# Latent heads placed last among the softmax heads, and the dilated branches mixed between them

## The chip, the cores and the metric

The kernel runs on one core of one Trainium2 chip. The metric is the device time of one execution in microseconds (us); less is better. TensorE (PE) does the matrix products, VectorE (DVE) and ScalarE (ACT) the elementwise work, GpSimd (POOL) some small work and the gathers; SyncE (SP) issues the loads of the weights.

## The reference

A first block of two layers on 256 tokens of width 1024, and then a second block of six sublayers. A layer of the first block is attention, a layer norm, a mixture of 16 experts and a layer norm. Only attention is touched. It has sixteen output heads of four kinds:

- four stick-breaking heads,
- four forgetting heads: causal softmax with a decay,
- four latent heads (MLA): causal softmax, with queries and keys of 64 + 32 = 96 features,
- four dilated heads. Each has three branches (window and dilation 128 and 1, 512 and 4, 2048 and 16), and each branch is a softmax of its own with its own projection, so there are 12 of these softmax heads with 64 features. With row maximum m and sum den, a branch has lse = m + log(den). The three outputs are added with the weights softmax(lse) over the branches, for every token and head.

```
outs.append(einsum('bhqn,bqnhd->bhqd', p / den, vb)); lses.append(m + log(den))
mix = softmax(stack(lses), axis=0)
o_dil = sum(mix * stack(outs), axis=0)
```

The sixteen head outputs are normalised (root mean square over the 64 features, with a gain) and multiplied by w_out. The second block needs modulation rows, c_act @ ada_w + ada_b, which depend on no token; the kernel computes them during attention.

## The kernel before, in words

Every engine has its own instruction stream, written by hand, and the streams meet at counting semaphores. The tally object `t` holds the counts, so `t.act_step.at(2)` is "two more steps of ScalarE than at the start of this part". One loop over the two layers is compiled once. The tokens are two tiles of 128.

**Weights and the ring.** SP loads every weight as a piece of 1 MB into `ring`, which has three slots, in one fixed order. A slot is free again when `raw_used` says so. A piece of w_in or w_out is split before TensorE multiplies it: ScalarE casts it to a high part (`split_scalar`, L420), VectorE subtracts that to get the low part (`split_vector`, L427) and gives the slot back in that instruction. A product is then three matmuls (L449 to L451). A piece of ada_w, 36 in a layer, is used unsplit by TensorE in eight matmuls (`ada_tensor`, L885), and the last of them gives the slot back. Pieces 0 to 27 are used before and during the softmax heads, then in the load order come the first two pieces of w_out, then pieces 28 to 35, then the rest of w_out. VectorE adds each finished group of rows to `rows` (`ada_vector`, L898), and TensorE can't start the next group before that.

**The twenty softmax heads**, numbers 0 to 19, are run by `softmax_heads_tensor`, `_scalar` and `_vector` in the order of `head_list`: forgetting 0 to 3, latent 4 to 7, dilated 8 to 19 (`DIL0 = NH - 12`). For one head i:

- scores: TensorE, L1640, for two heads at a time. With 64 features the two heads of a pair lie in rows 0 to 63 and 64 to 127 of the array; a latent head takes rows 0 to 95.
- mask: VectorE scales and masks the scores (L1709) and finds the row maxima (L1713), kept negated in `nmax`.
- exponentials: ScalarE, L1687, two activations with the sums in `den`.
- turn: TensorE transposes the probabilities (L1659), and ScalarE moves them out of PSUM (L1695, "move").
- output: TensorE, L1543 to L1545.
- use: VectorE takes 1/den (L1719) and multiplies the output by it (L1721).

The orders in the loop are written out. TensorE: scores of a later pair (even i), turn(i+1), the modulation pieces that `ADA_AT_HEAD` gives to head i, output(i). ScalarE: exponentials(i+1), move(i). VectorE: mask(i+2), use(i), and behind head 12 the addition of row group 2. Output(i) needs use(i-1).

**Behind the heads** (`attention_finish_*`). VectorE: two splits for w_out; the mix (L1786 to L1810); addition of row group 3 (L898), which needs pieces 28 to 31; sums of squares of the heads (L1815) and their mean (L1818); the multiplication by the inverse root (L1822); addition of group 4; the low parts of the turned heads (L643). ScalarE: two casts; logarithm of the sums (L1762); exponential for the weights (L1765); squares (L1767); the inverse root (L670, L672); the high parts (L631). TensorE: waits for both splits, does pieces 28 to 35, waits for VectorE's last step (the multiplication at L1822), then turns the heads (L618) and multiplies by w_out. A table load (ACT_TABLE_LOAD) is what ScalarE runs to change from exponentials to logarithms or back; the compiler puts it in, and it carries the line of the activation that needs it.

Of the kernel before, what the change touches and what calls it, by code (L numbers as in the profile page):

```python
# [158 lines left out]
def build(nc, A, out):  # L159
# [19 lines left out]
    with ctx:  # L179
# [1422 lines left out]
        def head_list():  # L1602
# [5 lines left out]
            for h in range(4):  # L1608
                out.append(dict(q=20 + h, k=24 + h, base=0, n=96, scale=96 ** -0.5, mask=0, forget=None,
                                v=lambda tt, h=h: kv[:, tt, h * P + 64:(h + 1) * P],  # L1610
                                out=heads_out[:, :, 8 + h, :]))
            for n in range(12):
# [3 lines left out]
                                out=dil_out[:, n // 4, :, n % 4, :]))  # L1616
            return out

        HEADS = head_list()
        NH = len(HEADS)  # L1620
        logits = lambda i: heads[:, i % 2, :]
# [59 lines left out]
        def softmax_heads_scalar(act, t):  # L1681
# [16 lines left out]
            for i in range(NH):  # L1698
                if i + 1 < NH:
                    exponentials(i + 1)  # L1700
                move(i)
            t.add(head=NH)

        def softmax_heads_vector(dve, t, l):
# [22 lines left out]
            for i in range(NH):  # L1727
                if i + 2 < NH:
                    mask(i + 2)
                use(i)  # L1730
                if i == 12:
                    ada_vector(dve, t, l, 2)
            t.add(head=NH)
# [3 lines left out]
        lse3 = lse[:, 0:3, :].rearrange("p b (h t) -> p b h t", t=NT)  # L1737
        DIL0 = NH - 12
# [17 lines left out]
        def attention_finish_scalar(act, t, l):  # L1756
# [4 lines left out]
            act.drain()  # L1761
            nc.scalar.activation(lse[:, 0:3, :].rearrange("p b n -> p (b n)"),  # L1762
                                 den[:, DIL0:NH, :].rearrange("p h t -> p (h t)"), ACT.Ln).then_inc(act_did, 1)
            act.wait_ge(dve_did, t.dve_step.at(1))
            nc.scalar.activation(lse[:, 0:3, :], lse[:, 0:3, :], ACT.Exp).then_inc(act_did, 1)  # L1765
            act.wait_ge(dve_did, t.dve_step.at(3))
            nc.scalar.activation(temp[:, 0:2048], wide[:, 0:2048], ACT.Square).then_inc(act_did, 1)  # L1767
            t.add(act_step=3, dve_step=4)
# [9 lines left out]
        def attention_finish_vector(dve, t, l):  # L1778
            m, total = lse[:, 3, :], lse[:, 4, :]
# [4 lines left out]
            dve.wait_ge(act_did, t.act_step.at(1))  # L1784
            nm = nmax[:, DIL0:NH, :].rearrange("p (b h) t -> p b (h t)", b=3)
            nc.vector.tensor_tensor(lse[:, 0:3, :], lse[:, 0:3, :], nm, ALU.subtract)  # L1786
            dve.drain()
            nc.vector.tensor_tensor(m, lse[:, 0, :], lse[:, 1, :], ALU.max)
            dve.drain()
            nc.vector.tensor_tensor(m, m, lse[:, 2, :], ALU.max)  # L1790
            dve.drain()
# [990 lines left out]
```

## Time and profile before

| | us |
|---|---|
| median of 3 runs (lowest, highest) | 2860.41 (2859.42, 2861.47) |
| the profiled execution's own time | 2854.96 |
| its span in the profile | 2853.2 |
| TensorE busy (matmul) | 2368.1, 83% of the span |
| VectorE busy | 1214.0, 43% |
| ScalarE busy | 840.6, 29% |
| mean granted TensorE clock | 0.88 |

The span is the time from the first to the last instruction in the profile. The profiled execution lies 5.45 us below the median of the runs. The granted clock is a share of the full 2.4 GHz; 0.50 is 1.2 GHz. In a row of the timeline the first number is the start in us from the start of the span, the second the duration of the group, `xN` the number of instructions, and the bracket the engine's idle time before it and what ended it. A row of several instructions covers the time from the first start to the last end. The start of a row with PE is that of a matmul; PEld is its weight load.

### The profile page before, as it was taken

To read this page: it belongs to the slowest core of one execution; us is meant where nothing else is said; L and a number is where in the kernel's file an instruction comes from. 1 tells how busy PE (TensorE), PEld (TensorE's weight loads), DVE (VectorE), ACT (ScalarE), POOL (GpSimd) and SP (SyncE) were. 2 spreads that over 40 slices of the span, in tenths; PEclk is the share of its full clock that TensorE was granted. 3 is DMA by queue.
4 is the path that set the end of the run, shared out by engine and by line. 5 is a ranking of instruction groups with operands and counts; after the bars stand their busy time and mean duration, and the time that the engine had idled before them with its cause. 6 is when DMAs were issued, how large, how long until landed. Compare 5 with 4: busy or idle time off the path is not lost.

```text
span 2853.2 us, 30033 instructions
## 1 busy us (share of the span) xinstructions
PE 2368.1 (83%) x11306; PEld 1625.9 (57%) x11306; DVE 1214.0 (43%) x1664; ACT 840.6 (29%) x1039; POOL 136.9 (5%) x144
## 2 busy tenths in 40 slices
PE   6877689995968779995999765799799786868997
PEld 5643444434835343442787654588588576646786
DVE  3445430004445440003455533555555556554555
ACT  3324210002324210001333322433433333233333
POOL 4000011110000011110000000000000000000000
PEclk9978899997978789998999866899899898558999
DMA  8557349994565539995454420355355243002453
GB/s 195 182 203 260 143 197 417 413 377 147 161 242 200 211 143 419 417 417 196 155 183 147 132 75 30 103 179 178 103 185 173 97 147 106 30 0 89 162 189 105
DMA packets 216512, 535.51 MB, mean 188 GB/s; under 512 B 24226, under 2 KB 63954, under 8 KB 190912
## 3 DMA queue, kind: packets, MB, share of 16 engines
q1 hardware_dynamic: 193584, 507.74, 49.7%
q0 software_dynamic: 14880, 12.90, 1.9%
q10 hardware_dynamic: 7920, 13.18, 1.3%
q8 instruction: 78, 1.28, 0.2%
q14 instruction: 50, 0.41, 0.0%
HBM read 602.42 MB, written 13.11 MB: 216 GB/s over the span
## 4 chain that ended last, share of the span: by engine, by line
PE 73%; DVE 12%; DMA 4%; ACT 4%; DVEq 4%; issue 3%; ACTq 0%; POOL 0%; SPq 0%; POOLq 0%
PE ps L449 14%; PE ps L450 14%; PE ps L451 14%; PE ps L1121 8%; PE ps L1144 4%; PE ps L1157 3%; DVE w_lo L427 2%; PE ps L885 2%; DMA ring<-in_ada_w 2%; PE ps L1179 2%; ACT w_hi L420 1%; PE ps L2448 1%; PE ps L1106 1%; PE ps L1543 1%; DVE temp L2528 1%
## 5 line engine op out<-in xcount | busy, mean ns | idle before, releaser
L427 DVE TENSOR_TENSOR w_lo<-ring,w_hi 128x2048 fp32r<-128x2048 f32 (+4 forms) x232 | 502.1, 2169 | 599.5 <-ACT w_hi L420 598.7
L420 ACT CAST w_hi<-ring 128x2048 fp32r<-128x2048 f32 (+4 forms) x232 | 418.2, 1807 | 666.1 <-PE ps L451 660.5
L449 PE MATMUL ps<-w_hi,XTh 128*128 128x512 f32 (+5 forms) x1248 | 481.7, 386 | 20.3 <-DVE XTl L641 11.8
L450 PE MATMUL ps<-w_lo,XTh 128*128 128x512 f32 (+5 forms) x1248 | 477.5, 383 | 0.0
L451 PE MATMUL ps<-w_hi,XTl 128*128 128x512 f32 (+5 forms) x1248 | 477.1, 382 | 0.0
L449 PEld LDWEIGHTS ps<-w_hi,XTh 128*128 128x128 f32 x1248 | 242.2, 194 | 69.4 <-DVE XTl L641 10.8
L451 PEld LDWEIGHTS ps<-w_hi,XTl 128*128 128x128 f32 x1248 | 241.9, 194 | 45.3
L450 PEld LDWEIGHTS ps<-w_lo,XTh 128*128 128x128 f32 x1248 | 242.6, 194 | 43.1
L885 PE MATMUL ps<-ring,mid 128*32 128x512 f32 x576 | 102.7, 748 | 61.8 <-DMA ring<-in_ada_w 39.0
L449 PE MATMUL ps<-w_hi,hTh 128*128 128x512 f32 x352 | 140.5, 399 | 11.2 <-DVE hTl L830 10.4
L450 PE MATMUL ps<-w_lo,hTh 128*128 128x512 f32 x352 | 139.3, 396 | 0.0
L451 PE MATMUL ps<-w_hi,hTl 128*128 128x512 f32 x352 | 139.1, 395 | 0.0
L1300 DVE TENSOR_TENSOR feat<-feat,ps 128x256 f32<-128x256 f32 x32 | 13.5, 421 | 218.7 <-ACT feat L1226 218.7
L1121 PE MATMUL ps<-moe_w,proj 128*64 128x512 f32 x416 | 93.8, 594 | 4.4 <-DMA moe_w<-in_w 2.5
L618 PE MATMUL ps<-ident,Y 128*128 128x128 f32 x96 | 23.6, 426 | 80.1 <-DVEq L2144 60.8
L843 DVE SCALAR_TENSOR_TENSOR Y<-ps,Y 128x512 f32<-128x512 f32 x96 | 66.1, 689 | 51.6 <-PE ps L451 51.6
L1121 PE MATMUL ps<-moe_w,feat 128*64 128x512 f32 x384 | 86.3, 593 | 0.0
L1306 DVE COPY feat<-ps 128x256 f32<-128x256 f32 x32 | 13.6, 425 | 170.5 <-PE ps L1128 170.5
L449 PEld LDWEIGHTS ps<-w_hi,hTh 128*128 128x128 f32 x352 | 67.5, 192 | 27.7 <-DVE hTl L830 11.4
L885 PEld LDWEIGHTS ps<-ring,mid 128*32 128x32 f32 x576 | 16.5, 122 | 116.7 <-DMA ring<-in_ada_w 71.6
L1144 PE MATMUL ps<-moe_w,feat 128*64 128x512 f32 x352 | 79.6, 594 | 0.0
L449 PE MATMUL ps<-XTh,w_hi 128*128 128x256 f32 x192 | 58.1, 302 | 24.6 <-DVE w_lo L427 24.6
(444 smaller groups left out, 3328.7 us busy)
## 6 DMA issues: line engine op xcount, KB each, us to landing
moe_w<-in_w SPq DMA_DIRECT2D x144, 1024.0 KB, 10.2
ring<-in_ffn_w SPq DMA_DIRECT2D x128, 1024.0 KB, 5.1
ring<-in_ada_w SPq DMA_DIRECT2D x72, 1024.0 KB, 5.9
proj<-in_w SPq DMA_DIRECT2D x48, 1024.0 KB
ring<-in_w_in SPq DMA_DIRECT2D x32, 948.0 KB, 5.1
ring<-in_mb_w_in SPq DMA_DIRECT2D x20, 1024.0 KB, 5.2
ring<-in_ml_w_in SPq DMA_DIRECT2D x12, 1024.0 KB, 5.2
ring<-in_w_out SPq DMA_DIRECT2D x8, 1024.0 KB, 6.3
```

The source lines that it names most:

```text
L420: nc.scalar.copy(w_hi[:, i, 0:n], ring[:, j, 0:n]).then_inc(hi_ready, 1)
L427: nc.vector.tensor_tensor(w_lo[:, i, 0:n], ring[:, j, 0:n], w_hi[:, i, 0:n].bitcast(F32), ALU.subtract).then_inc(raw_used, 1)
L449: nc.tensor.matmul(out, sh, mh, start=start, stop=False)
L450: nc.tensor.matmul(out, sh, ml, start=False, stop=False)
L451: return nc.tensor.matmul(out, sl, mh, start=False, stop=stop)
L843: nc.vector.scalar_tensor_tensor(yy, ps[:, 6 + tt, :], weight(tt), yy, ALU.mult, ALU.add).then_inc(y_used, 1)
L885: done_ = nc.tensor.matmul(ps[32 * j:32 * j + 32, 7, :], c_wide[:, feature, at_column:at_column + 32], piece[:, q, :], start=start, stop=stop)
L1106: last = nc.tensor.matmul(ps[:, 2 + j % 2, 0:n], x[:, tt, j, :], pick[:, g % 2, tt, 0:n], start=(tt == 0 and x is Xh), stop=(tt == NT - 1 ...
L1121: last = nc.tensor.matmul(ps[64 * hf:64 * hf + 64, f % 2, :], columns[:, j, :], w[:, :, c:c + 256], start=(j == 0), stop=(j == KD - 1))
L1144: last = nc.tensor.matmul(ps[64 * nh:64 * nh + 64, 6 + f % 2, :], hT[:, q, hf * 64:(hf + 1) * 64], fixed_w[u % 4][:, hf, c:c + 512], start ...
L1157: last = nc.tensor.matmul(ps[64 * hf:64 * hf + 64, 2 + m, 0:256], columns[:, j, :], over_w[n % 3][:, at_:at_ + 256], start=(j == 0), stop= ...
L1179: last = nc.tensor.matmul(ps[64 * nh:64 * nh + 64, 5, :], hT[:, q, hf * 64:(hf + 1) * 64], over_w[n % 3][:, c:c + 512], start=(hf == 0 and ...
```

## The change

The latent heads move from places 4 to 7 to places 16 to 19, and the twelve branches come to 4 to 15 (`DIL0 = 4`, `DIL1 = 16`). The mix moves from the finish into the heads. ScalarE takes the logarithm behind the move of head 15 and the exponential of the weights behind the move of head 17. VectorE does `mix_weights` (four operations on 24 or 8 columns) behind the use of head 16 and `mix_branches` (four small operations and five on 512 columns) behind the use of head 18. In the finish the mix and a drain of ScalarE go; the square now waits for a step that VectorE signals right behind its two splits.

```
--- before.py
+++ after.py
@@ -1605,19 +1605,22 @@
                 out.append(dict(q=4 + h // 2, k=6 + h // 2, base=(h % 2) * HD, n=HD, scale=HD ** -0.5, mask=0,
                                 forget=h, v=lambda tt, h=h: proj[:, tt, FOX + 512 + h * HD:FOX + 512 + (h + 1) * HD],
                                 out=heads_out[:, :, 4 + h, :]))
-            for h in range(4):
-                out.append(dict(q=20 + h, k=24 + h, base=0, n=96, scale=96 ** -0.5, mask=0, forget=None,
-                                v=lambda tt, h=h: kv[:, tt, h * P + 64:(h + 1) * P],
-                                out=heads_out[:, :, 8 + h, :]))
             for n in range(12):
                 out.append(dict(q=8 + n // 2, k=14 + n // 2, base=(n % 2) * HD, n=HD, scale=HD ** -0.5,
                                 mask=1 + n // 4, forget=None,
                                 v=lambda tt, n=n: proj[:, tt, DIL + 1536 + n * HD:DIL + 1536 + (n + 1) * HD],
                                 out=dil_out[:, n // 4, :, n % 4, :]))
+            for h in range(4):
+                out.append(dict(q=20 + h, k=24 + h, base=0, n=96, scale=96 ** -0.5, mask=0, forget=None,
+                                v=lambda tt, h=h: kv[:, tt, h * P + 64:(h + 1) * P],
+                                out=heads_out[:, :, 8 + h, :]))
             return out
 
         HEADS = head_list()
         NH = len(HEADS)
+        DIL0 = 4
+        DIL1 = DIL0 + 12
+        lse3 = lse[:, 0:3, :].rearrange("p b (h t) -> p b h t", t=NT)
         logits = lambda i: heads[:, i % 2, :]
         probs = lambda i: heads[:, 2 + i % 2, :]
         probsT = lambda i: heads[:, 4 + i % 2, :]
@@ -1699,7 +1702,48 @@
                 if i + 1 < NH:
                     exponentials(i + 1)
                 move(i)
+                if i == DIL1 - 1:
+                    nc.scalar.activation(lse[:, 0:3, :].rearrange("p b n -> p (b n)"),
+                                         den[:, DIL0:DIL1, :].rearrange("p h t -> p (h t)"), ACT.Ln).then_inc(act_did, 1)
+                elif i == DIL1 + 1:
+                    act.wait_ge(dve_did, t.dve_step.at(1))
+                    nc.scalar.activation(lse[:, 0:3, :], lse[:, 0:3, :], ACT.Exp).then_inc(act_did, 1)
+            t.add(act_step=2, dve_step=2)
             t.add(head=NH)
+
+        def mix_weights(dve, t):
+
+            m = lse[:, 3, :]
+            dve.wait_ge(act_did, t.act_step.at(1))
+            nm = nmax[:, DIL0:DIL1, :].rearrange("p (b h) t -> p b (h t)", b=3)
+            nc.vector.tensor_tensor(lse[:, 0:3, :], lse[:, 0:3, :], nm, ALU.subtract)
+            dve.drain()
+            nc.vector.tensor_tensor(m, lse[:, 0, :], lse[:, 1, :], ALU.max)
+            dve.drain()
+            nc.vector.tensor_tensor(m, m, lse[:, 2, :], ALU.max)
+            dve.drain()
+            nc.vector.tensor_tensor(lse[:, 0:3, :], lse[:, 0:3, :], m.unsqueeze(1).to_broadcast([P, 3, 8]),
+                                    ALU.subtract).then_inc(dve_did, 1)
+
+        def mix_branches(dve, t):
+            total = lse[:, 4, :]
+            dve.wait_ge(act_did, t.act_step.at(2))
+            nc.vector.tensor_tensor(total, lse[:, 0, :], lse[:, 1, :], ALU.add)
+            dve.drain()
+            nc.vector.tensor_tensor(total, total, lse[:, 2, :], ALU.add)
+            dve.drain()
+            nc.vector.reciprocal(total, total)
+            dve.drain()
+            nc.vector.tensor_tensor(lse[:, 0:3, :], lse[:, 0:3, :], total.unsqueeze(1).to_broadcast([P, 3, 8]),
+                                    ALU.mult)
+            dve.drain().then_inc(dve_did, 1)
+            for b in range(3):
+                w = lse3[:, b, :, :].rearrange("p h t -> p t h").unsqueeze(3).to_broadcast([P, NT, 4, HD])
+                nc.vector.tensor_tensor(dil_out[:, b], dil_out[:, b], w, ALU.mult)
+            dve.drain()
+            nc.vector.tensor_tensor(dil_out[:, 0], dil_out[:, 0], dil_out[:, 1], ALU.add)
+            dve.drain()
+            nc.vector.tensor_tensor(heads_out[:, :, 12:16, :], dil_out[:, 0], dil_out[:, 2], ALU.add)
 
         def softmax_heads_vector(dve, t, l):
             def mask(i):
@@ -1730,12 +1774,15 @@
                 use(i)
                 if i == 12:
                     ada_vector(dve, t, l, 2)
+                if i == DIL1:
+                    mix_weights(dve, t)
+                elif i == DIL1 + 2:
+                    mix_branches(dve, t)
+            t.add(act_step=2, dve_step=2)
             t.add(head=NH)
 
 
         OUT = [512, 512]
-        lse3 = lse[:, 0:3, :].rearrange("p b (h t) -> p b h t", t=NT)
-        DIL0 = NH - 12
 
         def head_blocks(l):
             src = lambda b, tt: wide[:, tt * D + b * P:tt * D + (b + 1) * P]
@@ -1758,14 +1805,9 @@
             project_first(act, t, split_scalar, OUT)
             t.add(raw=ADA_PIECES - ADA_IN_HEADS, ada=5)
 
-            act.drain()
-            nc.scalar.activation(lse[:, 0:3, :].rearrange("p b n -> p (b n)"),
-                                 den[:, DIL0:NH, :].rearrange("p h t -> p (h t)"), ACT.Ln).then_inc(act_did, 1)
             act.wait_ge(dve_did, t.dve_step.at(1))
-            nc.scalar.activation(lse[:, 0:3, :], lse[:, 0:3, :], ACT.Exp).then_inc(act_did, 1)
-            act.wait_ge(dve_did, t.dve_step.at(3))
             nc.scalar.activation(temp[:, 0:2048], wide[:, 0:2048], ACT.Square).then_inc(act_did, 1)
-            t.add(act_step=3, dve_step=4)
+            t.add(act_step=1, dve_step=2)
             rsqrt_scalar(act, t, 32)
             t.add(dve_step=1)
             turn_scalar(act, t, head_blocks(l)[1])
@@ -1776,52 +1818,24 @@
             project_move(act, t, split_scalar, 0, OUT, take)
 
         def attention_finish_vector(dve, t, l):
-            m, total = lse[:, 3, :], lse[:, 4, :]
             t.add(raw=ADA_IN_HEADS)
             dve.wait_ge(raw_used, t.raw.at(RAW))
             project_first(dve, t, split_vector, OUT)
             t.add(raw=-ADA_IN_HEADS)
+            dve.drain().then_inc(dve_did, 1)
+
+            ada_vector(dve, t, l, 3)
             dve.wait_ge(act_did, t.act_step.at(1))
-            nm = nmax[:, DIL0:NH, :].rearrange("p (b h) t -> p b (h t)", b=3)
-            nc.vector.tensor_tensor(lse[:, 0:3, :], lse[:, 0:3, :], nm, ALU.subtract)
-            dve.drain()
-            nc.vector.tensor_tensor(m, lse[:, 0, :], lse[:, 1, :], ALU.max)
-            dve.drain()
-            nc.vector.tensor_tensor(m, m, lse[:, 2, :], ALU.max)
-            dve.drain()
-            nc.vector.tensor_tensor(lse[:, 0:3, :], lse[:, 0:3, :], m.unsqueeze(1).to_broadcast([P, 3, 8]),
-                                    ALU.subtract).then_inc(dve_did, 1)
-            dve.wait_ge(act_did, t.act_step.at(2))
-            nc.vector.tensor_tensor(total, lse[:, 0, :], lse[:, 1, :], ALU.add)
-            dve.drain()
-            nc.vector.tensor_tensor(total, total, lse[:, 2, :], ALU.add)
-            dve.drain()
-            nc.vector.reciprocal(total, total)
-            dve.drain()
-            nc.vector.tensor_tensor(lse[:, 0:3, :], lse[:, 0:3, :], total.unsqueeze(1).to_broadcast([P, 3, 8]),
-                                    ALU.mult)
-            dve.drain().then_inc(dve_did, 1)
-            for b in range(3):
-                w = lse3[:, b, :, :].rearrange("p h t -> p t h").unsqueeze(3).to_broadcast([P, NT, 4, HD])
-                nc.vector.tensor_tensor(dil_out[:, b], dil_out[:, b], w, ALU.mult)
-            dve.drain()
-            nc.vector.tensor_tensor(dil_out[:, 0], dil_out[:, 0], dil_out[:, 1], ALU.add)
-            dve.drain()
-            nc.vector.tensor_tensor(heads_out[:, :, 12:16, :], dil_out[:, 0], dil_out[:, 2], ALU.add)
-            dve.drain().then_inc(dve_did, 1)
-
-            ada_vector(dve, t, l, 3)
-            dve.wait_ge(act_did, t.act_step.at(3))
             nc.vector.tensor_reduce(small[:, 7, 0:32], temp[:, 0:2048].rearrange("p (n d) -> p n d", d=HD),
                                     AX, ALU.add)
             dve.drain()
             nc.vector.tensor_scalar(rs[:, 0, 0:32], small[:, 7, 0:32], 1.0 / HD, 1e-6, ALU.mult,
                                     ALU.add).then_inc(dve_did, 1)
-            dve.wait_ge(act_did, t.act_step.at(4))
+            dve.wait_ge(act_did, t.act_step.at(2))
             w3 = wide[:, 0:2048].rearrange("p (n d) -> p n d", d=HD)
             nc.vector.tensor_tensor(w3, w3, rs[:, 2, 0:32].unsqueeze(2).to_broadcast([P, 32, HD]), ALU.mult)
             dve.drain().then_inc(dve_did, 1)
-            t.add(act_step=4, dve_step=5)
+            t.add(act_step=2, dve_step=3)
             ahead, t.ahead = t.ahead, 0
             ada_vector(dve, t, l, 4)
             t.add(raw=ADA_PIECES)
```

## Rows read from the trace of the kernel before

**Rows 1.** The page of the kernel before, its first line.
```profile
span 2853.2 us, 30033 instructions
```

**Rows 2.** Timeline, end of the heads, layer 0: start, us, engine, line, output<-input, [idle before].
```profile
253.18 0.46 ACT L1695 COPY heads<-ps 128x384 f32<-128x384 f32 x1
...
254.24 0.40 ACT L1687 ACTIVATE heads<-heads,nmax 128x128 f32<-128x128 f32 x1 [0.61 <-DVE nmax L1713]
...
257.86 0.17 DVE L1719 RECIPROCAL rden<-den 128x2 f32<-128x2 f32 x1 [0.46 <-PE ps L1545]
...
259.58 0.40 ACT L1687 ACTIVATE heads<-heads,nmax 128x128 f32<-128x128 f32 x1 [0.80 <-DVE nmax L1713]
...
260.61 0.55 PE L1659 MATMUL ps<-ident,heads 128*128 128x128 f32 x3 [0.90 <-ACT heads L1687]
...
261.09 1.06 PE L885 MATMUL ps<-ring,mid 128*32 128x512 f32 x8
...
262.09 0.43 PE L1543 MATMUL ps<-proj,heads 128*128 128x64 f32 x2
...
263.01 0.17 DVE L1719 RECIPROCAL rden<-den 128x2 f32<-128x2 f32 x1 [2.72 <-PE ps L1545]
...
264.57 0.17 DVE L1719 RECIPROCAL rden<-den 128x2 f32<-128x2 f32 x1 [1.04 <-PE ps L1545]
...
265.02 4.48 DVE L427 TENSOR_TENSOR w_lo<-ring,w_hi 128x2048 fp32r<-128x2048 f32 x2
```

**Rows 3.** Timeline of TensorE: scores of 96-row and 64-row heads, layer 0.
```profile
211.17 2.77 PE L1640 MATMUL ps<-feat 96*128 96x128 f32 x8
...
218.62 1.58 PE L1640 MATMUL ps<-feat 96*128 96x128 f32 x8 [0.21 <-DVE nmax L1713]
220.03 0.49 PE L1659 MATMUL ps<-ident,heads 128*128 128x128 f32 x3
...
250.46 0.93 PE L1640 MATMUL ps<-feat 64*128 64x128 f32 x8
251.32 0.55 PE L1659 MATMUL ps<-ident,heads 128*128 128x128 f32 x3
```

**Rows 4.** Timeline of all engines behind the heads, layer 0.
```profile
265.90 1.28 ACT L1762 ACT_TABLE_LOAD   x1
...
267.43 1.28 ACT L1765 ACT_TABLE_LOAD   x1
269.42 0.18 DVE L1786 TENSOR_TENSOR lse<-lse,nmax 128x24 f32<-128x24 f32 x1
...
269.64 1.93 PE L885 MATMUL ps<-ring,mid 128*32 128x512 f32 x8 [5.10 <-DVE w_lo L427]
...
270.38 0.22 ACT L1765 ACTIVATE lse<-lse 128x24 f32<-128x24 f32 x1 [1.66 <-DVE lse L1792]
270.63 0.17 DVE L1795 TENSOR_TENSOR lse<-lse 128x8 f32<-128x8 f32 x1 [0.29 <-ACT lse L1765]
...
274.43 0.69 DVE L1810 TENSOR_TENSOR wide<-wide 128x512 f32<-128x512 f32 x1
...
281.69 0.69 DVE L898 TENSOR_TENSOR rows<-rows,ps 128x512 f32 x1 [6.57 <-PE ps L885]
...
286.71 2.29 DVE L1822 TENSOR_TENSOR wide<-wide,rs 128x2048 f32<-128x2048 f32 x1 [1.87 <-ACT rs L672]
...
292.44 1.91 PE L885 MATMUL ps<-ring,mid 128*32 128x512 f32 x8 [0.67 <-DMA ring<-in_ada_w]
...
294.28 1.09 PE L618 MATMUL ps<-ident,wide 128*128 128x128 f32 x8
```

**Rows 5.** Stretches of 1 us: busy by engine, then PEclk, DMA share and GB/s.
```profile
264.00:265.00 1.00, 0.54 (x5) 0.40 (x4) 0.35 (x2) 1.00 (x1) 0.00 (x0) 1.00 0.85 295
267.00:268.00 1.00, 0.00 (x0) 0.00 (x0) 1.00 (x2) 0.97 (x3) 0.00 (x0) 0.50 0.00 0
```

**Rows 6.** Timeline of TensorE: the first piece behind the heads, layer 1.
```profile
928.40 1.93 PE L885 MATMUL ps<-ring,mid 128*32 128x512 f32 x8 [5.10 <-DVE w_lo L427]
```

More of the change, by code:

```diff
@@ L1783, in attention_finish_vector @@
             t.add(raw=-ADA_IN_HEADS)
-            dve.wait_ge(act_did, t.act_step.at(1))
-            nm = nmax[:, DIL0:NH, :].rearrange("p (b h) t -> p b (h t)", b=3)
-            nc.vector.tensor_tensor(lse[:, 0:3, :], lse[:, 0:3, :], nm, ALU.subtract)
-            dve.drain()
-            nc.vector.tensor_tensor(m, lse[:, 0, :], lse[:, 1, :], ALU.max)
-            dve.drain()
-            nc.vector.tensor_tensor(m, m, lse[:, 2, :], ALU.max)
-            dve.drain()
-            nc.vector.tensor_tensor(lse[:, 0:3, :], lse[:, 0:3, :], m.unsqueeze(1).to_broadcast([P, 3, 8]),
-                                    ALU.subtract).then_inc(dve_did, 1)
-            dve.wait_ge(act_did, t.act_step.at(2))
-            nc.vector.tensor_tensor(total, lse[:, 0, :], lse[:, 1, :], ALU.add)
-            dve.drain()
-            nc.vector.tensor_tensor(total, total, lse[:, 2, :], ALU.add)
-            dve.drain()
-            nc.vector.reciprocal(total, total)
-            dve.drain()
-            nc.vector.tensor_tensor(lse[:, 0:3, :], lse[:, 0:3, :], total.unsqueeze(1).to_broadcast([P, 3, 8]),
-                                    ALU.mult)
-            dve.drain().then_inc(dve_did, 1)
-            for b in range(3):
-                w = lse3[:, b, :, :].rearrange("p h t -> p t h").unsqueeze(3).to_broadcast([P, NT, 4, HD])
-                nc.vector.tensor_tensor(dil_out[:, b], dil_out[:, b], w, ALU.mult)
-            dve.drain()
-            nc.vector.tensor_tensor(dil_out[:, 0], dil_out[:, 0], dil_out[:, 1], ALU.add)
-            dve.drain()
-            nc.vector.tensor_tensor(heads_out[:, :, 12:16, :], dil_out[:, 0], dil_out[:, 2], ALU.add)
             dve.drain().then_inc(dve_did, 1)
             ada_vector(dve, t, l, 3)
-            dve.wait_ge(act_did, t.act_step.at(3))
+            dve.wait_ge(act_did, t.act_step.at(1))
             nc.vector.tensor_reduce(small[:, 7, 0:32], temp[:, 0:2048].rearrange("p (n d) -> p n d", d=HD),
```

## The prediction

> **What bounds the kernel now.** I read the page for the whole, then the timeline of all engines around the place from which the code is taken and the place to which it goes, then the granted clock there. The profiled execution spans 2853.2 us [rows 1]. The layer loop runs twice and both passes look alike: the first stream piece behind the heads starts at 269.64 in the first and at 928.40 in the second [rows 4, 6], so I work out the first pass and double.
>
> Two stretches matter. The first is the tail of the heads [rows 2]. It is a ring of short waits through three engines: use (VectorE), then the next mask, the exponentials (ScalarE), the turn, one modulation piece and the output (TensorE), and use again. No engine is full; every step waits for the one before it. VectorE ends with the use of head 19 at 264.57 and starts the two splits of the output projection's weights at 265.02. They take 4.48 us and nothing is between.
>
> The second stretch is what follows [rows 4]. TensorE has waited 5.10 us for the second split when it takes piece 28 at 269.64. The last of the eight pieces starts at 292.44 after a wait for its transfer, and the turn of the mixed heads starts at 294.28, right behind it. The mix lies under this stream: VectorE works on it from 269.42 to 275.12 (274.43 and 0.69), is idle until the pieces let it add row group 3 at 281.69, and has the normalised heads ready at 289.00 (286.71 and 2.29). TensorE comes for them 5.3 us later. So the mix ends no wait now, while the splits before it end one.
>
> **What the change removes.** Thirteen VectorE operations, two ScalarE activations and two table loads leave the stretch from 265.9 to 275.1. They are hidden by the stream, so I cost their removal at nothing. It only lets the square start sooner, but its sum still stands behind the addition at 281.69. A gain is excluded as long as the stream ends later than 289.00.
>
> **What it adds, on ScalarE, behind head 15's move.** The move of head 15 starts at 253.18 and takes 0.46 [rows 2], to 253.64. Then come a table load, the logarithm, and a table load back. From the first load (265.90) to the end of the second (267.43 and 1.28) are 2.81 us [rows 4]. The second load ran ahead of the wait: its exponential started only at 270.38. So the exponentials of head 17 start at about 256.45 and not at 254.24, 2.2 us late. The bounds are 0, if no load is needed, and 2.8, if ScalarE had no idle time to set against it; I take 2.2, as the rows give it.
>
> The Trainium skill, "ScalarE: Activation LUTs", section "What ACT_TABLE_LOAD costs", says that a switch is the load of 1.28 us and a drain of about 1.38 us more, which speaks against this change. The rows show the load of 1.28 alone: the logarithm's whole stretch is 2.81 us with two of them. By the page's price the result would be about 5.5 us higher, some 2877 us (rival 3). Its section "Table sets: the hidden batching unit" says that a logarithm and an exponential share one set; here each had its own load, so the trace disagrees (second half of rival 1).
>
> **On VectorE, behind head 16's use.** From the exponentials of head 17 (254.24) to the use of head 16 (257.86) are 3.62 us; from 256.45 this gives 260.07. Before it the mask of head 18 is long done; the turn and the output have no other late input, but TensorE restarts a little sooner after its shorter wait, so I take 259.85. The use takes 0.45 (264.57 to 265.02 for the same pair), then the four small operations of the weights 0.96 (269.42 to 270.38). The mask of head 19 starts at 261.25, its exponentials 1.27 later at 262.5 (from the use at 257.86 plus 0.45 to 259.58), the turn 1.03 later at 263.55 (259.58 to 260.61), the output of head 18 1.48 later at 265.03 (to 262.09), its use 0.92 later at 265.95 (to 263.01). That is 2.94 us late. The exponential of the weights is covered by ScalarE's wait for that mask, since ScalarE has nothing else there. What queues behind its wait is the exponentials of head 19, and they need the later mask anyway.
>
> **On VectorE, behind head 18's use.** The second part of the mix runs from 270.63 to 275.12, 4.42 us to the start of what follows. The use of head 18 is over at 266.40, so the use of head 19 starts at 270.82 and the splits at 271.27. Against 265.02 that is **6.25 us late**. Of the 4.4 us the old idle time between the two uses hides 1.1. TensorE doesn't wait for the mix, since the output of head 19 only needs the use of head 18; ScalarE casts both pieces in time. Who waits is the split, then the ring's slots, the transfers of pieces 29 and 30, and TensorE at piece 28.
>
> **The order of the heads.** Scores of two 64-row heads take 0.93 us, those of two 96-row heads 1.58 at the full clock and 2.77 at the lower one [rows 3]. To the turn behind them it is 0.86 against 1.41. The latent pairs leave places 2 and 3. Place 2 runs at the lower clock and everything there stands on TensorE: between 0 and 1.1 us less (2.77 scaled by 0.93 over 1.58 is 1.63), and I take 0.7, since the clock rises soon after and gives part back. In place 3 the turn then waits for ScalarE, 0.4 less. In place 8 the turn of head 13 comes 0.4 later; in place 9 the extra 0.65 lies under the table loads. Sum: 0.7 us less a pass. The masks, exponentials, outputs and pieces are the same ones in both orders, and no transfer is moved: SP's queue keeps its order, and POOL has nothing here.
>
> **The sum.** Per pass 6.25 - 0.7 = 5.55 us, in two passes 11.1 us. Nothing behind can take it in: the slots of the ring are held by the two unsplit pieces, so no transfer runs ahead in the meantime. The profiled execution took 2854.96 us and would take 2866.1. The median of the runs shown is 2860.41, 5.45 above it, and would be 2871.5. A measurement of this kernel tells about 0.2% (5.7 us) from no change; the forecast is +0.39%.
>
> **Rivals.**
> 1. *Loads cost nothing.* If the logarithm needs no switch, or the load falls into ScalarE's idle time, only VectorE's part stays: 0.96 + 4.42 - 1.1 = 4.3 us, less 0.7, twice: +7.2, 2867.6. For it: ScalarE idles 0.6 to 1.9 us before most heads. Against: two loads per mix in the trace. Chance 0.10. With one shared set one load of 1.28 goes, and the time is 2869.0, inside the forecast's own spread.
> 2. *The clock falls in the tail.* While it did the last output TensorE was granted 1.00; 2.5 us after that work ended it was at 0.50, the lower of its two levels [rows 5]. The change puts waits of about 2 us between the turns of heads 17, 18 and 19. If the clock falls there, the piece of head 18 takes 1.93 us for 1.06 [rows 2, 4], and the turn and output some 0.45 more: 1.3 us a pass, 2874.1. For it: idle time in the tail doubles. Against: the present gaps of about 1 us keep 1.00. Chance 0.12.
> 3. *A switch costs more than its load* between two heads, for instance as much again, because ScalarE must first come to rest: twice 1.28 more a pass, all on the way to head 17's exponentials, 2876.6. Against: the loads at 265.90 and 267.43 start 1.53 us apart, with the logarithm between them, which leaves no room for it [rows 4]. Chance 0.03. It is what the page on the activation tables says.
> 4. *The stream catches up* (not slower). Eight pieces take 24.6 us from 269.64 to 294.28, of which TensorE works 15.4 (8 by 1.93). The 9.2 us of waits for transfers could take in the whole 6.25 if pieces 28 to 30 had landed while VectorE was late. Then only the order of heads counts: -1.4, 2859.0. It decides at the moment when the slots of the two weight pieces are given back: before the splits the delay vanishes, behind them it stays. The code gives them back in the split itself, so I give it 0.08. To be faster by over 0.2% the order of the heads would have to give four times what I took; chance 0.02 of that.
> 5. *The change doesn't do what it says:* if the mix came to lie outside the heads, nothing would move, 2860.4. The code has it between the uses, and the counts of the semaphores leave no other place; under 0.02, within the last case.
>
> **How the numbers follow.** The forecast has 0.65, rivals 1 to 3 have 0.25 and rivals 4 and 5 the last 0.10. Its own spread goes from 2868 to 2874 (the load between one and two, the head order between 0 and 1.5). The range takes in rivals 1 to 3 and small changes of the clock in later stages: 2865.5 to 2877. Slower by over 0.2%: the forecast and rivals 1 to 3, less 0.04 for the low end of rival 1 and small sizes, 0.86. Same: rivals 4 and 5 and those 0.04, less what is faster, 0.11. Faster 0.03.
>
> **What would show it.** Right: the gap between the uses of heads 18 and 19 is near 4.9 us and not 1.56; table loads appear between head 15's move and head 17's exponentials; TensorE's wait before piece 28 grows from 5.1 to some 8 us; the span from piece 28 to the turn stays near 24.6 us; the heads' start of layer 1 is unchanged. Wrong: the first split starts under 2 us later, the stretch from piece 28 to the turn shrinks by several us, or the mix turns up behind the splits. If the time is lower than 2866 and the split is 6 us late, a later stage gave it back, and my claim that nothing behind takes it in fails.

## The result, and the profile after

The change makes the kernel slower: 2873.9 us (2872.89 to 2875.12, 5 runs) against 2859.42 for the kernel before in the same series (2852.24 to 2861.47). The ratio is 1.0057, with a 95% interval of 1.0042 to 1.0072, or 16.3 us (12.0 to 20.6); the two medians differ by 14.5. The sum had 11.1 us. The direction and the range held; by the ratio about a third of the loss was missing from the sum, by the medians about a quarter.

The span went from 2853.2 us [rows 1] to this:

```profile
span 2873.3 us, 30031 instructions
```

The tail of the heads in the timeline of the changed kernel, layer 0, same columns as [rows 2]. Lines behind L1608 have moved: L1698 is the move, L1706 the logarithm, L1690 the exponentials, L1763 the first instruction of a use, L1662 the turn.

```profile
252.01 0.46 ACT L1698 COPY heads<-ps 128x384 f32<-128x384 f32 x1
...
252.49 1.28 ACT L1706 ACT_TABLE_LOAD   x1
...
254.03 1.28 ACT L1690 ACT_TABLE_LOAD   x1
...
255.32 0.40 ACT L1690 ACTIVATE heads<-heads,nmax 128x128 f32<-128x128 f32 x1
...
258.75 0.17 DVE L1763 RECIPROCAL rden<-den 128x2 f32<-128x2 f32 x1 [2.52 <-PE ps L1545]
...
261.39 0.40 ACT L1690 ACTIVATE heads<-heads,nmax 128x128 f32<-128x128 f32 x1 [1.02 <-DVE nmax L1757]
...
262.44 0.86 PE L1662 MATMUL ps<-ident,heads 128*128 128x128 f32 x3 [2.15 <-ACT heads L1690]
...
263.23 1.93 PE L885 MATMUL ps<-ring,mid 128*32 128x512 f32 x8
...
265.09 0.69 PE L1543 MATMUL ps<-kv,heads 128*128 128x64 f32 x2
...
266.40 0.17 DVE L1763 RECIPROCAL rden<-den 128x2 f32<-128x2 f32 x1 [4.60 <-PE ps L1545]
...
271.25 0.16 DVE L1763 RECIPROCAL rden<-den 128x2 f32<-128x2 f32 x1
271.69 4.48 DVE L427 TENSOR_TENSOR w_lo<-ring,w_hi 128x2048 fp32r<-128x2048 f32 x2
```

What to see: the two table loads stand where they were expected, one behind head 15's move and one ahead of head 17's exponentials. The uses of heads 18 and 19 are 4.85 us apart, for 1.56 before. And in between is what the sum left out: the turn of head 19 takes 0.86 us for 0.55 and the piece behind it 1.93 for 1.06 [rows 2], because the clock has fallen. The stretches show it, columns as in [rows 5]:

```profile
260.00:262.00 2.00, 0.28 (x3) 0.15 (x2) 1.65 (x6) 0.83 (x4) 0.00 (x0) 1.00 0.99 383
262.00:264.00 2.00, 1.56 (x7) 0.67 (x11) 0.00 (x0) 1.41 (x5) 0.00 (x0) 0.63 0.32 123
264.00:266.00 2.00, 2.00 (x13) 0.91 (x5) 0.00 (x0) 2.00 (x2) 0.00 (x0) 0.52 0.00 0
```

Behind the heads, TensorE's timeline of the changed kernel, answering to [rows 4]:

```profile
276.30 1.93 PE L885 MATMUL ps<-ring,mid 128*32 128x512 f32 x8 [8.37 <-DVE w_lo L427]
...
295.96 1.91 PE L885 MATMUL ps<-ring,mid 128*32 128x512 f32 x8 [1.25 <-DMA ring<-in_ada_w]
300.27 3.48 PE L885 MATMUL ps<-ring,mid 128*32 128x512 f32 x8 [2.40 <-DMA ring<-in_ada_w]
303.69 1.10 PE L618 MATMUL ps<-ident,wide 128*128 128x128 f32 x8
```

The wait before piece 28 is 8.37 us for 5.10. Piece 35 waited 2.40 us for its transfer, then took 3.48 us for the 1.91 of before at 292.44, and the turn came 27.39 us behind piece 28, not 24.64. In this profile the stream did not catch up; it got longer.

The start of the heads differs a little between profiles, so the runs are compared by times from the first scores of the pass (196.70 in the kernel before, 195.98 in the changed one). Two numbers stand for layers 0 and 1:

| kernel | use 17 | use 18 | first split | piece 28 | turn of the mixed heads | ratio to before (95%) |
|---|---|---|---|---|---|---|
| before | 63.05, 63.05 | 66.31, 66.30 | 68.32, 68.32 | 72.94, 72.93 | 97.58, 97.84 | |
| the change | 65.30, 65.24 | 70.42, 70.37 | 75.71, 75.66 | 80.32, 80.27 | 107.71, 106.15 | 1.0057 (1.0042 to 1.0072) |
| e1 order alone | 62.53, 62.54 | 67.83, 67.84 | 70.51, 70.52 | 75.12, 75.14 | 100.64, 98.51 | 1.0009 (0.9994 to 1.0024) |
| e2 weights in heads | 65.20, 65.25 | 70.37, 70.37 | 73.05, 72.39 | 77.66, 77.00 | 102.05, 100.00 | 1.0027 (1.0015 to 1.0040) |
| e3 no switch | 63.31, 63.32 | 68.74, 68.75 | 74.03, 74.04 | 78.64, 78.65 | 101.86, 101.60 | not comparable |
| e4 the change again | 65.20, 65.22 | 70.38, 70.34 | 75.66, 75.63 | 80.27, 80.24 | 107.30, 106.97 | 1.0055 (1.0036 to 1.0075) |
| e5 change, TensorE kept busy | 65.21, 65.21 | 68.75, 68.76 | 74.04, 74.04 | 78.65, 78.66 | 101.51, 103.52 | 1.0037 (1.0024 to 1.0051) |
| e6 order, TensorE kept busy | 62.53, 62.53 | 65.95, 65.95 | 67.96, 67.97 | 72.58, 72.58 | 97.11, 95.52 | 0.9991 (0.9979 to 1.0003) |
| e7 change, splits ahead | 65.25, 67.10 | 70.37, 72.54 | 70.82, 72.99 | 75.43, 77.60 | 98.46, 101.64 | 1.0019 (1.0005 to 1.0033) |
| e8 before, splits ahead | 63.05, 63.06 | 66.30, 68.20 | 66.87, 68.65 | 71.50, 73.26 | 96.37, 99.28 | 0.9988 (0.9976 to 1.0000) |
| e9 order, busy, splits ahead | 62.58, 62.55 | 66.00, 65.97 | 66.57, 66.54 | 71.20, 71.17 | 95.52, 97.04 | 0.9972 (0.9963 to 0.9981) |
| e10 the same, stream busy | 62.53, 62.57 | 65.95, 66.00 | 66.52, 66.57 | 71.14, 71.19 | 94.70, 95.27 | 0.9974 (0.9965 to 0.9984) |

Within the heads these times repeat to some hundredths of a us; where two passes of one kernel differ, the clock did.

### The profile page after: what moved, and what is told of

It reads as the page before. It is cut to its first block, busy times and chain, and to the rows that moved or that the text cites. A ratio compares the mean times of both kernels' runs of the same rounds, so it can differ in the third digit from the quotient of the medians.

```text
span 2873.3 us, 30031 instructions
## 1 busy us (share of the span) xinstructions
PE 2379.5 (83%) x11306; PEld 1628.3 (57%) x11306; DVE 1213.5 (42%) x1664; ACT 842.0 (29%) x1039; POOL 136.8 (5%) x144
## 4 chain that ended last, share of the span: by engine, by line
PE 73%; DVE 11%; DMA 4%; ACT 4%; DVEq 4%; issue 3%; ACTq 0%; POOL 0%; SPq 0%; POOLq 0%
PE ps L449 14%; PE ps L450 14%; PE ps L451 14%; PE ps L1121 8%; PE ps L1144 4%; PE ps L1157 3%; PE ps L885 2%; DMA ring<-in_ada_w 2%; DVE w_lo L427 2%; PE ps L1179 2%; ACT w_hi L420 1%; PE ps L2462 1%; PE ps L1106 1%; PE ps L1543 1%; DVE temp L2542 1%
## 5 line engine op out<-in xcount | busy, mean ns | idle before, releaser
L885 PE MATMUL ps<-ring,mid 128*32 128x512 f32 x576 | 108.5, 781 | 69.8 <-DMA ring<-in_ada_w 39.9
L449 PEld LDWEIGHTS ps<-w_hi,hTh 128*128 128x128 f32 x352 | 67.2, 191 | 27.8 <-DVE hTl L830 11.4
L449 PE MATMUL ps<-XTh,w_hi 128*128 128x256 f32 x192 | 58.1, 302 | 24.6 <-DVE w_lo L427 24.6
```

Of the source, the lines that this page charges most:

```text
L449: nc.tensor.matmul(out, sh, mh, start=start, stop=False)
L885: done_ = nc.tensor.matmul(ps[32 * j:32 * j + 32, 7, :], c_wide[:, feature, at_column:at_column + 32], piece[:, q, :], start=start, stop=stop)
```

## The experiments

### e1: the order alone

```diff
-            for h in range(4):
-                out.append(dict(q=20 + h, k=24 + h, base=0, n=96, scale=96 ** -0.5, mask=0, forget=None,
...
             for n in range(12):
...
+            for h in range(4):
+                out.append(dict(q=20 + h, k=24 + h, base=0, n=96, scale=96 ** -0.5, mask=0, forget=None,
...
-        DIL0 = NH - 12
+        DIL0 = 4
...
```

> Only the order of the heads is changed; the mix stays behind the splits. Theory A (the change costs what it puts ahead of VectorE's two weight splits, and the order itself gives a little back): the splits start 0.7 us earlier in a pass, the time is 1.4 us below that of before, so no difference that can be told. Rival B (the latent pairs, 1.58 us for 0.93, hurt in the last places and are part of the loss): 2 to 4 us above before.

Measured: 1.0009, nothing that can be told; rival B's 2 to 4 us lie inside the interval, so only the trace speaks here. In it the splits start 2.2 us later and not 0.7 earlier. Up to the use of head 17 the order gives 0.5 us, as it should. Then the clock falls at the turn of head 19, after a wait of 1.07 us, with none of the work of the mix in the heads:

```profile
264.02 0.90 PE L1659 MATMUL ps<-ident,heads 128*128 128x128 f32 x3 [1.07 <-ACT heads L1687]
264.85 1.94 PE L885 MATMUL ps<-ring,mid 128*32 128x512 f32 x8
```

Neither theory had this. What delays the splits here is the clock and not the time that the scores of the latent pairs take, where rival B put the loss; e6 tests that.

### e2: logarithm, exponential and weights in the heads, the rest behind the splits

```diff
-                elif i == DIL1 + 2:
-                    mix_branches(dve, t)
...
             project_first(dve, t, split_vector, OUT)
             t.add(raw=-ADA_IN_HEADS)
+            mix_branches(dve, t)
             dve.drain().then_inc(dve_did, 1)
```

> The logarithm, the exponential and the four small operations stay between the heads as in the change, the second part of the mix (4.4 us of VectorE) goes back behind the splits. Theory A: use of head 18 is still 2.2 to 3.5 us late, the gap from it to the use of head 19 is 1.56 us again, so the splits start 2 to 3 us late and the time is 5 to 7 us above before. Rival C (most of the loss is VectorE's second part): 1 to 3 us above before. Rival D (most of the loss comes with the clock, whatever causes the idle time): over 9 us above.

Measured: 1.0027, 7.7 us. The splits start 4.7 and 4.1 us late, where I expected 2 to 3, with the use of head 18 exactly as late as in the change (70.37). So the second part of the mix costs 2.6 to 3.3 us a pass at the splits, the rest comes ahead of it. Rival C falls: its 1 to 3 us lie below the interval (4.3 to 11.4 us). Rival D is not excluded by the time, since its 9 us lie inside; e5 decides against it. Theory A has the right time, but the use of head 18 is 4.1 us late for its 2.2 to 3.5, with some 1.7 us of clock that I had not counted, and in layer 0 the gap to the use of head 19 is 2.23 us and not 1.56, since the clock is still down there.

### e3: no switch of tables

The kernel leaves the logarithm out, so its weights for the branches are not those of the reference.

```diff
                     nc.scalar.activation(lse[:, 0:3, :].rearrange("p b n -> p (b n)"),
-                                         den[:, DIL0:DIL1, :].rearrange("p h t -> p (h t)"), ACT.Ln).then_inc(act_did, 1)
+                                         den[:, DIL0:DIL1, :].rearrange("p h t -> p (h t)"), ACT.Copy).then_inc(act_did, 1)
```

> The change with a copy in place of the logarithm, so the weights of the mix are not the reference's; the two table loads between heads 15 and 17 go, everything else stays. Theory A: exponentials of head 17 start behind their mask again, use of head 18 is 1 us late, not 2.9, and the splits start 3.7 us later than before (relative to the start of the heads); the clock doesn't fall at the turn of head 19. Time 7 to 9 us above before, about half of what the change costs. Rival D (the extra clock loss comes from the late stream alone and not from the gaps in the tail): 11 us or more above.

ScalarE's timeline: the copy stands where the logarithm stood, and the exponentials of head 17 wait for their mask again.

```profile
256.15 0.46 ACT L1698 COPY heads<-ps 128x384 f32<-128x384 f32 x1
256.51 0.22 ACT L1706 ACTIVATE lse<-den 128x24 f32<-128x24 f32 x1
257.57 0.40 ACT L1690 ACTIVATE heads<-heads,nmax 128x128 f32<-128x128 f32 x1 [0.84 <-DVE nmax L1757]
```

They start 1.98 us earlier than in the change (57.36 for 59.34 from the first scores). Only 1.63 of it arrive at the splits (74.03 for 75.66). The splits are 5.7 us late, where I expected 3.7, in the main since the clock falls in the tail here too; that part of the expectation was wrong. The total, 2898.45 us, says nothing: with other numbers in the mix the expert stage of layer 1 took 27 us longer (from 1088 to 1156 us of the kernel before). That other experts are chosen is the obvious reason, but I didn't follow it.

### e4: the change again

The kernel of the change, unaltered.

> The change itself, on the same chip as the three above. 14 to 17 us above before. Theory A: the same clock pattern as in its first profile, low at the turn of head 19 and in piece 35. If the clock falls elsewhere in this profile and the time is the same, the clock's share is spread over the run.

Measured: 1.0055, and in both passes the pattern of the first profile: use of head 18 at 70.4 with the clock down at the turn of head 19, and the turn 27.0 and 26.7 us behind piece 28. The late, low piece 35 is no accident of one profile.

### e5: the change, with TensorE kept busy in the tail

```diff
+        KEEP_BUSY = {16: 7, 18: 8}
...
+            def keep_busy(n):
+                for _ in range(n):
+                    nc.tensor.matmul(ps[:, 0, 0:P], ident[:, :], ident[:, :], start=True, stop=True)
...
+                if i in KEEP_BUSY:
+                    keep_busy(KEEP_BUSY[i])
                 if i + 1 < NH:
                     turn(i + 1)
```

> The change, with extra matmuls on TensorE that write a PSUM bank nobody reads, 7 before the turn of head 17 and 8 before the turn of head 19, where it waits 1.85 and 2.15 us for ScalarE. Theory E (about 1.8 us of the late use of head 18 is the clock, which falls at the turn of head 19): the clock stays at 1.00 through the outputs, use of head 18 at about 68.6 us from the start of the heads and not 70.4, the splits at 73.9 and not 75.7, the time 3 to 5 us below the change. Rival F (TensorE is slow there for another reason, or the extra matmuls cost what they save): use of head 18 at 70.4 or later, the time that of the change.

TensorE's timeline, then the stretch. The profile counts each of these matmuls as two instructions, so x16 are the eight before the turn of head 19.

```profile
264.08 2.00 PE L1675 MATMUL ps<-ident 128*128 128x128 f32 x16
266.39 0.55 PE L1663 MATMUL ps<-ident,heads 128*128 128x128 f32 x3 [0.30 <-ACT heads L1697]
266.87 1.07 PE L885 MATMUL ps<-ring,mid 128*32 128x512 f32 x8
```

```profile
264.00:268.00 4.00, 3.69 (x31) 2.50 (x30) 1.61 (x6) 2.60 (x8) 0.00 (x0) 1.00 0.62 241
```

The extra work fits in the wait, the clock stays at 1.00, turn and piece are back at 0.55 and 1.07, and the use of head 18 comes at 68.75: 1.65 us of its lateness was the clock. The splits start 5.7 us late in both passes, for the sum's 5.55, and the time is 10.6 us above before (1.0037), for its 11.1. The turn of the mixed heads, though, is 3.9 us late in layer 0 and 5.7 in layer 1: in layer 0 the stretch behind piece 28 is 1.8 us shorter than before, so the stream did catch up in part. Against 15.7 us for e4 the extra matmuls bring back about 5 us; the two intervals overlap, but six of the seven runs of e5 lie below the fastest of e4 (2873.05). In the trace theory E holds and rival F falls. Rival D of e2 falls too, since about two thirds of the loss remain with the clock held in the tail.

### e6: the order alone, with TensorE kept busy

To e1, `keep_busy` of e5 with

```diff
+        KEEP_BUSY = {17: 2, 18: 4}
```

> The order alone, with 2 extra matmuls before the turn of head 18 and 4 before the turn of head 19, in waits of 0.48 and 1.07 us. Theory E: the clock no longer falls in the tail, use of head 18 at 65.8 us from the start of the heads and not 67.8, the splits at 67.8 to 68.0, which is 0.4 us earlier than before the change: the gain of the order that the sum had, and 2 to 5 us below the order alone. Rival F: the clock falls as it did, splits at 70.5.

```profile
261.29 1.11 PE L1672 MATMUL ps<-ident 128*128 128x128 f32 x8
262.52 0.55 PE L1660 MATMUL ps<-ident,heads 128*128 128x128 f32 x3
262.99 1.07 PE L885 MATMUL ps<-ring,mid 128*32 128x512 f32 x8
```

Six small matmuls move the splits from 70.5 to 67.96. That is 0.36 us ahead of the kernel before: the order's own gain, which e1 hid. The time is 0.9991 of before, with an interval that takes in 1, and 5 us below e1 by the medians (2857.7 and 2862.7), though the intervals of the two overlap.

### e7: the change, with both splits ahead of the second part of the mix

```diff
                 elif i == DIL1 + 2:
+                    t.add(raw=ADA_IN_HEADS)
+                    dve.wait_ge(raw_used, t.raw.at(RAW))
+                    project_first(dve, t, split_vector, OUT)
+                    t.add(raw=-ADA_IN_HEADS)
                     mix_branches(dve, t)
...
         def attention_finish_vector(dve, t, l):
-            t.add(raw=ADA_IN_HEADS)
-            dve.wait_ge(raw_used, t.raw.at(RAW))
-            project_first(dve, t, split_vector, OUT)
-            t.add(raw=-ADA_IN_HEADS)
```

> The change, with VectorE's two splits put ahead of the second part of the mix and the use of head 19; all the work of the change stays between the heads or behind the splits. Theory A (what counts is only what stands ahead of the splits): first split at about 70.9 us from the start of the heads and not 75.7, piece 28 at 75.5, the time 8 to 10 us below the change, 5 to 8 above before. If the mix itself is on the path wherever it stands, the turn behind the stream comes no earlier than in the change.

VectorE's timeline: use of head 18, splits, mix (from L1731), use of head 19.

```profile
269.85 0.17 DVE L1763 RECIPROCAL rden<-den 128x2 f32<-128x2 f32 x1 [4.60 <-PE ps L1545]
270.09 0.29 DVE L1765 TENSOR_TENSOR wide<-ps,rden 128x128 f32<-128x128 f32 x1
270.30 4.48 DVE L427 TENSOR_TENSOR w_lo<-ring,w_hi 128x2048 fp32r<-128x2048 f32 x2
274.70 0.16 DVE L1731 TENSOR_TENSOR lse<-lse 128x8 f32<-128x8 f32 x1
...
279.10 0.16 DVE L1763 RECIPROCAL rden<-den 128x2 f32<-128x2 f32 x1
```

The same instructions in another order: 1.0019, 5.4 us above before and some 10 us below the change (1.0055). In layer 0 the split starts at 70.82, as expected. In layer 1 the clock fell already before head 16's use (64.58 for 62.73), and everything is 2.2 us later. What is left here of the loss comes ahead of the use of head 18, which in layer 0 is as late as in the change (70.37); the second part of the mix costs nothing that can be seen where it stands behind the splits.

### e8: the kernel before, with the splits ahead of the use of head 19

```diff
+                if i == NH - 1:
+                    t.add(raw=ADA_IN_HEADS)
+                    dve.wait_ge(raw_used, t.raw.at(RAW))
+                    project_first(dve, t, split_vector, OUT)
+                    t.add(raw=-ADA_IN_HEADS)
                 use(i)
...
```

The four lines are gone from `attention_finish_vector`.

> The kernel before with one thing changed: both splits stand ahead of the use of head 19. Theory A: first split at 66.8 us from the start of the heads and not 68.3, the second bound by ScalarE's second cast at about 69.2, piece 28 at 71.5 and not 72.9, 1 to 1.4 us less a pass and 2 to 3 in all, within the noise of the timed runs but seen in the trace. Rival G (the stream's pace is set by the transfers whatever TensorE's start, so an earlier start is lost): the turn stays at 97.6 to 97.8.

In layer 0 the split starts 1.45 us earlier and the turn comes 1.2 us earlier (96.37), which speaks against rival G, but it is one pass. In layer 1 the clock fell in the tail (use of head 18 at 68.20 for 66.30), though not one instruction had changed up to there. So the kernel before stands at the edge too, and the time, 0.9988 with an interval that ends at 1, is not told from no change.

### e9 and e10: what can be had

e9 has the new order, the mix behind the splits, the extra matmuls of e6 and the splits ahead of the use of head 19. e10 adds matmuls in the stream:

```diff
         def attention_finish_tensor(pe, t, l):
+            for _ in range(14):
+                nc.tensor.matmul(ps[:, 0, 0:P], ident[:, :], ident[:, :], start=True, stop=True)
...
-            ada_tensor(pe, t, ADA_IN_HEADS, ADA_PIECES)
+            for i in range(ADA_IN_HEADS, ADA_PIECES):
+                ada_tensor(pe, t, i, i + 1)
+                if i + 1 < ADA_PIECES:
+                    for _ in range(4):
+                        nc.tensor.matmul(ps[:, 0, 0:P], ident[:, :], ident[:, :], start=True, stop=True)
```

> The new order of the heads with the mix behind the splits, the 2 and 4 extra matmuls in the tail, and both splits ahead of the use of head 19. Theories A and E together: use of head 18 at 65.95 us from the start of the heads, first split at 66.5 and not 68.3, piece 28 at 71.1 and not 72.9. 1.8 us less a pass than before, 3 to 6 us less in all; the turn at 95 to 96. Rival G: the turn stays at 97 or later.

> The same, with 14 extra matmuls before piece 28 and 4 between any two of the pieces 28 to 35, so that TensorE has work in the waits for the stream. Theory E for the stream: the clock stays at 1.00, pieces 32 to 35 take 1.9 us each from the start, and the stretch from piece 28 to the turn is 1 to 2 us shorter, as far as the transfers let it. Rival H (the stream is set by its transfers and VectorE's addition, the clock only fills their waits): the stretch keeps its 23 to 25 us, and the time is that of the version without, or a little above, since the extra matmuls stand in TensorE's order ahead of landed pieces.

e9 is 0.9972 of before (0.9963 to 0.9981), 8 us less, where I expected 3 to 6: faster than both kernels. Its turn comes at 95.52 in layer 0, as expected, and at 97.04 in layer 1, where rival G had it. So G is not excluded for every pass. e10, TensorE's timeline:

```profile
278.70 1.06 PE L885 MATMUL ps<-ring,mid 128*32 128x512 f32 x8 [0.94 <-DMA ring<-in_ada_w]
279.70 1.16 PE L1767 MATMUL ps<-ident 128*128 128x128 f32 x8
281.20 1.91 PE L885 MATMUL ps<-ring,mid 128*32 128x512 f32 x8 [0.35 <-DMA ring<-in_ada_w]
...
290.81 1.91 PE L885 MATMUL ps<-ring,mid 128*32 128x512 f32 x8 [0.70 <-DMA ring<-in_ada_w]
292.65 1.09 PE L618 MATMUL ps<-ident,wide 128*128 128x128 f32 x8
```

The clock stays at its upper level through the stream, and the stretch from piece 28 to the turn is 23.56 and 24.08 us for e9's 24.32 and 25.87. That is the 1 to 2 us of theory E, but also within the 23 to 25 us of rival H, and the timed ratio is the same, 0.9974, as H has it. The other runs favour H: e3, e5 in layer 0 and e6 in layer 1 did this stretch in 22.9 to 23.2 us with the clock at its lower level for most of it. The whole stretch, from piece 28 to the turn, layer 0, in before, e5 and e10, columns as in [rows 5]:

```profile
269.64:294.28 24.64, 17.41 (x64) 2.76 (x65) 9.88 (x16) 5.16 (x6) 0.00 (x0) 0.64 0.95 340
278.68:301.54 22.86, 16.51 (x64) 2.67 (x64) 5.36 (x4) 4.88 (x5) 0.00 (x0) 0.66 0.97 355
269.09:292.65 23.56, 19.37 (x120) 8.91 (x120) 10.26 (x18) 5.16 (x6) 0.00 (x0) 1.00 0.98 358
```

The DMA engines are busy for 95 to 98% of it at either clock, and for 93 to 100% in all 24 passes profiled. From this the stream goes in the main at the pace of its transfers, though no run changed these alone; what the clock adds is at the last piece, where that finds it down.

## Why the prediction was right, and what its sum left out

**What bounds the kernel, and who waits.** Right. The splits, not the mix, end TensorE's wait, and what is put ahead of them arrives there in full. e7 shows it best: only the place of the splits differs, and some 10 us come back. Rival 4 (the stream catches up) had its condition right, and in the changed kernel the stretch behind piece 28 grew. But "nothing behind can take it in" was too strong: in e3 and e5 the splits are 5.7 us late and the turn 3.8 to 5.7. Rival 4's count of TensorE's work in the stream, 15.4 us, was too low: it is busy for 17.4 of the 24.6 us, because part of the pieces behind 31 ran at the lower clock.

**ScalarE's switches.** Two loads, 2.83 us from 252.49 to 255.32, as the rows gave it. Exponentials of head 17 start 1.8 us later than before from the first scores (59.34 for 57.54), and 2.0 later than without the switch (e3). Rivals 1 and 3 fall with that. The Trainium skill, "ScalarE: Activation LUTs", section "What ACT_TABLE_LOAD costs", adds a drain of 1.38 us to every switch; between 252.49, 254.03 and 255.32 there is no room for one. Its section "Table sets: the hidden batching unit" says that a logarithm and the exponential behind it need one load; in this program each had its own.

**VectorE's part.** The use of head 16 to head 17's and 18's went as worked out: with the clock held (e5) the use of head 18 is 2.44 us late, where the sum has 2.94 less 0.7 for the order. Use 18 to use 19 is 4.85, where I had 4.87.

**The order of the heads.** The size was about right (0.5 us at the use of head 17, 0.36 at the splits in e6, for 0.7), but the step that the masks, exponentials, outputs and pieces are the same, so that only the scores count, failed: with the new order the clock fell in the tail in every profile without extra matmuls.

**The clock, the step that failed.** The sum put the clock in the tail at nothing. I had it as rival 2 with 0.12 and 1.3 us a pass, argued from waits growing to 2 us. It came in both passes, and it cost more. In the tail it was 1.65 us (e4 against e5, 70.38 and 68.75). Behind it the stretch from piece 28 to the turn, which I held fixed at 24.6 us (24.6 and 24.9 before), took 27.4 and 25.9. In layer 1 nearly all of the difference is piece 35 at a falling clock, 2.83 us for 1.91. In layer 0 it is 1.57 us of 2.75 (3.48 for 1.91); the other 1.2 is the last transfer, which let piece 35 start 23.97 us behind piece 28 and not 22.80, and its cause stays open. In both kernels the clock goes down some 104 us behind the first scores; before, the turn at 97.6 was over by then, and in the changed kernel piece 35 of layer 0 starts at 104.3. In the first profile the splits are 7.4 us late in each pass, the stretches behind add 2.8 and 1.0, and the rest is small: the heads of layer 0 start 0.7 us earlier, and behind the turns of layer 1 two places add 1.3 us each, one of them a run of 16 matmuls in the expert stage that took 4.97 us for 3.65. That is, within 0.3, the 20.1 us between the two spans. The timed runs differ by less (14.5 us by the medians), because the profiled execution of the kernel before was 4.5 us below its median in this series and that of the changed one 1.2 above. The reason that I gave, waits grown to 2 us, is not needed: e1 has a wait of 1.07 us and no mix, and the clock falls. That the measured 2873.9 lies next to the 2874.1 of rival 2, and further from the forecast's 2871.5, is in part luck, since rival 2 had nothing for the stream.

**What stays open.** Why the clock falls at head 19 in one profile and not in the other: in layer 1 of e8 it fell at that turn after a wait of 0.90 us, the same as in the kernel before, where it held. Of the 16 passes profiled without extra matmuls (before, the change, e1 to e4, e7, e8) it fell in the tail in 13; the other three are both of before and layer 0 of e8. With extra matmuls it fell in none of 8. That more work on TensorE in its waits holds the clock is shown; what tips it without that work isn't. The scatter of the kernel before (2851.23 to 2871.22 in 24 runs) may be the same thing, but that is only argued.

## What to carry to other kernels

Ask of hidden work what hides it and what stands next to it in its engine's order: the mix was free behind the two splits and cost some 6 us a pass ahead of them, table loads included, though VectorE was idle for 5.7 of the 10 us from 255 on, where it moved to. When an engine's queue starts a stream of transfers, put the instruction that frees the buffers first and everything else behind it. Where TensorE stands in a chain of short waits, price the chain at both clock levels that the profile shows, and if the lower one is dear, a handful of matmuls in its waits is a cheap test and sometimes the remedy.

## What the runs showed of the hardware

- A few matmuls whose result nobody reads hold the clock: 0.7 to 2 us of them per wait, 15 a pass in e5 and 6 in e6, kept it at 1.00 where it had fallen to 0.50 in every pass of the same kernel without them. By the timed runs they brought about 5 us each time, a difference hardly wider than its noise; in the trace it is the 1.65 us a pass of e5 and the 2.5 of e6 at the splits.
- Pieces 28 to 31 take 1.06 us at the full clock, pieces 32 to 35 take 1.91 at the same clock (e10, 278.70 and 281.20), with the same eight matmuls (four in the code). The code differs in that the first kind writes four 32-row groups of the bank in turn and the second only two; that this is the reason was not tested. So the 1.91 at 292.44 in [rows 4] was the full clock, not the lower one as my count of 8 by 1.93 took it, and at the lower clock such a piece takes up to 3.48 (300.27 in the changed kernel, where 1.93 at 276.30 is a piece of the first kind).
- Up to the first fall of the clock the heads repeat from profile to profile within 0.1 us over 65 us (use of head 17 in the change, e2, e4 and e5: 65.20 to 65.30), so differences of a few tenths can be read there which the scatter of the timed runs hides.
